# A routed-expert layer: experts ranked by load, tiles sized by rank, tokens and weights gathered through index tables

**Trace summary.** How to read it: one execution, slowest core, us unless ns; L and a number is a source line. 1 busy time by engine, 2 the same in 40 slices (tenths; PEclk the granted TensorE clock), 3 DMA queues, 4 the chain that set the end, 5 groups by cost and what they waited for, 6 DMA issues and landing times. The chain is left out here.

```text
span 1588.3 us, 31547 instructions; the slowest of 8 cores (1556.5 to 1588.3 us)
## 1 busy us (share of the span) xinstructions
PE 1287.3 (81%) x11134; PEld 700.9 (44%) x11134; DVE 694.2 (44%) x1518; ACT 809.4 (51%) x1086; POOL 307.8 (19%) x412
## 2 busy tenths in 40 slices
PE   1899998999899799967787876988299999999600
PEld 0444444566556444434444443665244444444200
DVE  2566653555555621135556462444122222222278
ACT  2244438899898422259999987443022222222122
POOL 0233331111111111111111111133401110001161
PEclk9999998999999899979899988988599999999855
DMA  9433306899798546459899997543499999999397
GB/s 187 109 116 121 107 1 102 105 118 115 102 117 107 84 48 72 66 74 113 108 115 114 119 109 123 186 157 121 139 290 264 284 305 307 301 299 309 130 305 319
DMA packets 145230, 248.92 MB, mean 157 GB/s; under 512 B 78000, under 2 KB 85040, under 8 KB 137904
## 3 DMA queue, kind: packets, MB, share of 16 engines
q0 software_dynamic: 52608, 117.48, 43.3%
q1 hardware_dynamic: 92464, 129.35, 31.0%
HBM read 234.22 MB, written 121.63 MB: 224 GB/s over the span
## 5 line engine op out<-in xcount | busy, mean ns | idle before, releaser
L208 PE MATMUL pair<-s_QT,s_KT 64*128 64x256 bf16 (+1 forms) x2304 | 237.5, 282 | 56.0 <-ACT s_PTf L189 39.4
L189 ACT ACTIVATE s_PT<-pair 128x1024 bf16<-128x1024 f32 (+1 forms) x288 | 263.3, 1030 | 25.7 <-PE pair L208 25.0
L189 ACT ACTIVATE s_PTf<-pair 128x1024 bf16<-128x1024 f32 (+1 forms) x288 | 264.6, 1031 | 18.6 <-PE pair L208 16.8
L659 PE MATMUL bank<-s_V,s_PT 128*128 128x129 bf16 x2240 | 183.6, 226 | 16.5 <-issue 10.7
L659 PEld LDWEIGHTS bank<-s_V,s_PT 128*128 128x128 bf16 x2240 | 132.4, 100 | 78.7 <-issue 78.3
L896 PE MATMUL bank<-s_Vp,s_PTf 128*128 128x65 bf16 x2240 | 127.0, 201 | 16.2 <-DVE s_PTf L199 11.1
L1270 DVE TENSOR_TENSOR s_aT<-s_sg,pair 128x512 bf16<-128x512 f32 x64 | 44.0, 687 | 219.5 <-PE pair L146 219.5
L208 PEld LDWEIGHTS pair<-s_QT,s_KT 64*128 64x128 bf16 x2304 | 79.6, 95 | 119.9 <-issue 89.0
L896 PEld LDWEIGHTS bank<-s_Vp,s_PTf 128*128 128x128 bf16 x2240 | 91.1, 101 | 82.7 <-issue 82.2
L146 PE MATMUL bank<-s_Otok,s_hT 128*128 128x512 bf16 x512 | 122.4, 383 | 0.0
L1265 ACT ACTIVATE s_sg<-pair 128x512 f32<-128x512 f32 x64 | 38.2, 597 | 163.4 <-PE pair L146 163.4
(11 more groups left out here) (181 smaller groups left out, 1810.2 us busy)
## 6 DMA issues: line engine op xcount, KB each, us to landing
ys_scratch<-s_ysb POOLq DMA_DIRECT2D x64, 512.0 KB, 11.9
s_Otok<-xb SPq DMA_DIRECT2D x32, 512.0 KB, 4.0
xs_scratch<-zeros SPq DMA_DIRECT2D x64, 256.0 KB, 7.0
wg_scratch<-wg POOLq DMA_DIRECT2D x64, 256.0 KB, 7.1
wu_scratch<-wu POOLq DMA_DIRECT2D x64, 256.0 KB, 7.3
wd_scratch<-wd POOLq DMA_DIRECT2D x64, 256.0 KB, 8.1
s_wdb<-wd_scratch SPq DMA_DIRECT2D x16, 1024.0 KB, 13.5
s_xc<-xb SPq DMA_DIRECT2D x16, 512.0 KB, 4.0
```

The lines of the kernel that those rows point to most:

```text
L189: e.activation(out=PT[:, g % RING, :].rearrange("p (z n) -> p z n", z=2)[:, :, 0:n], in_=pairs[g % 2][:, :].rearrange("p (z n) -> p z n", ...
L208: mm = e.matmul(out=banks[2 * (g % 2) + z][:, k * 256:(k + 1) * 256 - q0], lhsT=KT[64 * z:64 * z + 64, st["d"], kb * 128:(kb + 1) * 128], ...
L659: mm = e.matmul(out=banks[4 + 2 * (u % 2) + z][:, q * 129:(q + 1) * 129], lhsT=PT[:, g % RING, at0:at0 + 128], rhs=V[:, st["kb"] + k, st[" ...
```

**Starting point.**

- runs: median 1594.31 us, 1587.02 to 1596.18 (3 runs)
- the profiled execution: 1589.86 us, span of its slowest core (core 5) 1588.3 us
- spans of the eight cores: 1556.5 to 1588.3 us
- PE, DVE, ACT, POOL busy on core 5: 81%, 44%, 51%, 19% of the span
- bytes moved by core 5: 248.92 MB in 145230 packets

**Computes.**

```python
x = x + jnp.concatenate([o_d, o_f], axis=-1) @ w_out[l]
hm = _rmsnorm(x, norm_ffn_g[l]).reshape(B * S, D)          # D = 1024
...
g_probs = softmax(hm @ wg_r + bg_r); g_w, g_idx = top_k(g_probs, 1)      # 1 of 4 groups
sel = expert logits of that group; top_v, top_i = top_k(sel, 2)          # 2 of its 4 experts
weights = g_w * softmax(top_v)
combine = sum(one_hot(expert_ids, 16) * weights)
for e in range(16):
    a = silu(hm @ w_gate[e]) * (hm @ w_up[e])              # 1024 -> 512
    y = y + combine[:, e:e+1] * (a @ w_down[e])            # 512 -> 1024
x = x + y
return _rmsnorm(x, norm_final_g)
```

**Modification.** The order of the experts, their room, and the way in which rows reach them are changed.

- **Ranks with room.** On each core the experts are sorted by their load. Rank `r` has `ROOM[r]` slots, 512 for the heaviest down to 224, 5248 in all (46 tiles, the last of a rank cut short) instead of 8192 (64 tiles).
- **Index tables.** `place` now also writes, for four tiles, one-hot factors `who` and `where`; PE multiplies them (`tell`) to a table of which token sits in which slot (`keep_table`). `order_experts` computes ranks, the rows of each rank's weights (`widx`), and a selection `pick` by which PE turns the table into `ids`, token numbers by tile of slots. Slots that no token took hold token 0.
- **Gathers.** POOL gathers weights (`weight_rows`, 128 rows of 8 KB) and tokens (`token_rows`, 128 rows of 2 KB from `hm_scratch`, 32 to 96 in short tiles), into four buffers `xg`. The scatters, the zeros and the transposing DMAs are gone.
- **Turning on PE.** PE turns each gathered tile (`turn_x`, 8 transposes into bank 7), DVE copies it to `xgT` (`keep_x`). The down projection therefore has three banks instead of four.
- **Queues.** The stores of `ysb` move from POOL's queue to SP's; all gathers are on POOL's.
- **The shares** of the two experts (`dve_shares`, `act_shares`) move from the end of `c1` to the start of `c2`, behind the first four turned tiles.
- `ovf` is set when a rank's load exceeds its room. By the counts above the tightest rank of any core (core 4) has 13 slots to spare.

```diff
-NSLOT = NEXP * CAP
-NJ = CAP // 128
+ROOM = [512, 448, 448, 384, 384, 352, 320, 320, 288, 288, 288, 256, 256, 256, 224, 224]
+TILES = [(n + 127) // 128 for n in ROOM]
+FIRST = [sum(TILES[:r]) for r in range(NEXP + 1)]
...
+            def weight_rows(e, w_d, r, out, landed):
+
+                e.indirect_dma_start(out=out[:].rearrange("p a b -> p (a b)"), out_offset=None, in_=w_d[:, :],
+                                     in_offset=bass.IndirectOffsetOnAxis(ap=widx[:, r:r + 1], axis=0),
+                                     bounds_check=bcreg, oob_is_err=False).then_inc(landed, 16)
+
+            def token_rows(e, t):
+
+                m = slot_tile(t)[2]
+                e.indirect_dma_start(out=xg[t % 4][0:m, :], out_offset=None, in_=hm_d[:, :],
+                                     in_offset=bass.IndirectOffsetOnAxis(ap=ids[0:m, t:t + 1], axis=0),
+                                     bounds_check=bcreg, oob_is_err=False).then_inc(xg_in[t % 4], 16)
...
@@ block c1, gpsimd @@
-                            if tk >= 6 and tk % 4 == 2:
-                                scatter(tk // 4 - 1)
-                        scatter(3)
-                        e.wait_ge(scattered, 16 * 32)
+                        e.wait_ge(widx_ok, 1)
+                        weight_rows(e, wgb_d, 0, wg0, w0_in[0])
+                        weight_rows(e, wub_d, 0, wu0, w0_in[1])
+                        for i in range(4):
+                            e.wait_ge(hm_out[i], 16 * 4)
+                        e.wait_ge(ids_ok, 1)
+                        for t in range(4):
+                            token_rows(e, t)
...
@@ block c1, vector, place(m) and the end @@
+                            step(e.tensor_tensor(out=hit[:], in0=iota[:, 0:64].unsqueeze(1).broadcast_to([128, 8, 64]),
+                                                 in1=q8.broadcast_to([128, 8, 64]), op=ALU.is_equal))
+                            e.tensor_scalar(out=who[:, :, 0:64], in0=hit[:], scalar1=pcol, scalar2=None, op0=ALU.mult)
...
+                            e.tensor_tensor(out=where[:], in0=iota[:].unsqueeze(1).broadcast_to([128, 8, 128]),
+                                            in1=r8.broadcast_to([128, 8, 128]), op=ALU.is_equal).then_inc(located, 1)
...
+                        keep_table(2)
                         choose(3)
+                        order_experts()
                         place(3)
...
+                        room_left()
+                        keep_table(3)
+                        e.wait_ge(picked, 1)
+                        e.tensor_copy(out=ids[:], in_=banks[2][:, 64:64 + NT]).then_inc(ids_ok, 1)
...
@@ block c2, sparse_sp @@
-                        e.dma_start_transpose(out=xgT[ex % 2][:], in_=xs_d[ex * CAP:(ex + 1) * CAP, :]).then_inc(xgT_in[ex % 2], 16)
-                        sp_weights(e, sp, ex, 8, 8)
...
+                        e.dma_start(out=ys_d[row:row + m, :], in_=ysb[t % 4][0:m, :]).then_inc(ys_out[t % 4], 16)
...
@@ block c2, sparse_pool @@
+                    def weights(r):
+                        b2 = r % 2
+                        if r >= 2:
+                            e.wait_ge(sp["gated"], 8 * (r - 1))
+                        weight_rows(e, wgb_d, r, wgb[b2], sp["wg_in"][b2])
+                        weight_rows(e, wub_d, r, wub[b2], sp["wu_in"][b2])
+
+                    def down_weights(r):
+                        if r >= 2:
+                            e.wait_ge(sp["downed"], 2 * FIRST[r - 1])
+                        weight_rows(e, wdb_d, r, wdb[r % 2], sp["wd_in"][r % 2])
+
+                    down_weights(0)
+                    for r in range(1, NEXP):
+                        for t in range(FIRST[r], FIRST[r + 1]):
+                            e.wait_ge(xg_turned, t - 3)
+                            token_rows(e, t)
+                        weights(r)
+                        down_weights(r)
...
@@ block c2, sparse_pe @@
+                    def turn_x(t):
+                        m = slot_tile(t)[2]
+                        e.wait_ge(xg_in[t % 4], 16 * (t // 4 + 1))
+                        if t >= 1:
+                            e.wait_ge(xgT_ok, t)
+                        pTv = banks[7].bitcast(BF16)
+                        for c in range(8):
+                            last = e.transpose(out=pTv[:, c * 128:c * 128 + m], in_=xg[t % 4][0:m, c * 128:(c + 1) * 128],
+                                               identity=identb[0:m, 0:m])
+                        last.then_inc(xg_turned, 1)
...
+                        pe_gate_up(e, sp, b2, ft, r * 4 + ft, ROOM[r], lambda c: xgT[b2][:, c, 0:ROOM[r]])
```

More of the change, by code:

```diff
@@ L18 @@
 CAP = 512
-NSLOT = NEXP * CAP
-NJ = CAP // 128
-OVF_AT = float(CAP)
+ROOM = [512, 448, 448, 384, 384, 352, 320, 320, 288, 288, 288, 256, 256, 256, 224, 224]
+TILES = [(n + 127) // 128 for n in ROOM]
+FIRST = [sum(TILES[:r]) for r in range(NEXP + 1)]
+NT = FIRST[NEXP]
+ROW = [sum(ROOM[:r]) for r in range(NEXP + 1)]
+NO_TILE = 999.0
 LAG = 3
@@ L40, in other_qtiles, with slot_tile @@
     return js
+def slot_tile(t):
+    r = max(r for r in range(NEXP) if FIRST[r] <= t)
+    j = t - FIRST[r]
+    return r, j, min(128, ROOM[r] - 128 * j)
 def own_tile(tk):
@@ L156, in turn_weights @@
             cols = slice(1024 * part, 1024 * part + 1024)
[L157 to L165, removed]
+            e.dma_start(out=dst[ex * 128:(ex + 1) * 128, cols], in_=w[ex][:, cols]).then_inc(turned16[ex], 16)
         def x_rows(n):
@@ L1191, in rank, with tell @@
                             last.then_inc(ranked, 1)
+                        def tell(m):
+                            e.wait_ge(located, m + 1)
+                            for k in range(8):
+                                last = e.matmul(out=banks[3][:, 256:384], lhsT=who[:, k, :], rhs=where[:, k, :],
+                                                start=(k == 0), stop=(k == 7))
+                            last.then_inc(tabled, 1)
                         turn_o(0)
@@ new lines, in sparse_sp @@
+                def sparse_sp(e):
+                    for t in range(NT):
+                        r, j, m = slot_tile(t)
+                        row = ROW[r] + 128 * j
+                        e.wait_ge(sp["y_v"], t + 1)
+                        e.wait_ge(sp["y_a"], t + 1)
+                        e.dma_start(out=ys_d[row:row + m, :], in_=ysb[t % 4][0:m, :]).then_inc(ys_out[t % 4], 16)
+                    e.wait_ge(sp["downed"], 2 * NT)
+                    e.dma_start(out=gbn, in_=g_fin.broadcast_to([128, 1024])).then_inc(g_in, 16)
@@ L1603, in _perm, with _ranking @@
     return p.reshape(128, 512).astype(ml_dtypes.bfloat16)
+def _ranking():
+    p = np.arange(128)
+    rk = np.zeros((128, 354), np.float32)
+    rk[:, 0] = p
+    rk[:, 1] = np.where(p < 64, 1.0, 128.0)
+    rk[:, 2:18] = np.arange(16)
+    tile = np.full((128, 16, 16), 0.0, np.float32)
+    for q in range(128):
+        ex, j = q % 64 // 4, q % 4
+        for r in range(16):
+            tile[q, r, ex] = FIRST[r] + j if j < TILES[r] else NO_TILE
+    rk[:, 18:274] = tile.reshape(128, 256)
+    rk[:, 274:290] = ROOM
+    rk[:, 290:306] = ROW[:16]
+    rk[:, 306:322] = 128 * np.arange(16)
+    rk[:, 322:338] = 15 - np.arange(16)
+    rk[:, 338:354] = np.arange(16)
+    return rk
 def prep(inputs):
```

429 lines of the change are left out of this document (264 added, 165 removed).

**Predicted.** Among the experts PE, at its peak, set the pace with DMA also full. Experts -74.0, loop ahead +2.7, way to the first gate matmul +4.5 sum to -66.8 us: 1594.3 becomes 1528 us, range 1503 to 1566.

**Outcome.** The edit saved 5.5% of the run time.

The changed kernel takes 1508.19 us (median of 4 runs, 1505.42 to 1510.68), the kernel before 1595.24 (4 runs); ratio 0.9447, 95% interval 0.9411 to 0.9484. The profiled execution took 1506.86 us (span of its slowest core, 7: 1504.9), against 1589.86: 83.0 us less, where the prediction had 66.8.

The account below looks back on a forecast made before the run.

Parts of the forecast that it names:

- PE paces: Rival: among the experts DMA gets 350 or more, so PE sets the pace; experts 244 to 254 us, 1501 to 1512; chance 0.17.
- PE's side of the experts: Experts: matmuls of n columns cost n / 2.4 + 2.5 ns; with turning, PE needs 241 us against 331.5.
- covered: Experts: DVE's added copy of a turned tile, 683 ns every 5 us or so, hides on an engine busy 27 of 100 us.
- DMA paces the smaller ranks: Experts: at 320 GB/s a core, DMA sets the pace from 384 slots down; ranks sum to 263.8 us.
- the hot row: Experts: the 1152 empty slots all gather token 0; repeated reads of one row add 6 us.
- the loop: Stage ahead of the experts: DVE's waits for `s_xc` give -5.7, `place` and `tell(2)` add work; sum +2.7 us.
- the way from the last `choose`: Ahead of the experts, to the first gate matmul: 27.0 us becomes 31.5, +4.5, with about 3 for barrier and branch.
- The rest: Attentions and end: removing the zeros (16.8 MB) gives 0, as no engine waits for them; the end also changes by 0.
- DMA is dearer: Rival: among the experts gathers get only 275 to 300 GB/s; experts 286 to 308 us, 1542 to 1564; chance 0.20.
- Slower: Rival: gathers on one software queue stay at 217 GB/s; experts 389 us, kernel 1645; chance 0.06.
- no change: Rival: among the experts, the same time as before, at 245 to 255 GB/s; chance 0.03.
- the dense path: Rival: one rank overflows and 64 rounds of 20.7 us replace 345.6 among the experts; about 2570 us; chance 0.01.

Follow-up runs that it names:

- the run with spread rows: Changed kernel, but empty slots gather the token numbered like their row in the tile, not token 0: 1511.07 us, ratio 0.9452 (0.9302 to 0.9602).

**Why the prediction was right, and the step that failed.**

- **The number.** 1508 lies inside the range but below the forecast's own 1518 to 1540, in the band of the rival "PE paces" (1501 to 1512), whose experts of 244 to 254 us did not come. It is the sum of two misses: the attentions gave 23 us that stood at nothing, and the experts and the way to them gave 10 less than forecast. That these stayed inside the range is in part luck.
- **PE's side of the experts** held: n / 2.4 + 2.5 ns (3.03 us for 16 x 448), turns 0.45, ranks of 23.76 us at 512 once the bank wait of 1.1 is counted. That wait was missed ("covered": I looked at DVE's load, not at two turns in a row); in the change only two ranks have four tiles after the first, 2.1 us.
- **That DMA paces the smaller ranks** held: waits for weights come from rank 7 on (I said 3), 18.5 us in all. The experts came out at 275.9 on the slowest core and 277.1 in the mean, not 271.6. The mis-sized term is the hot row: 6 us forecast, 11.3 measured. Without it the sum gave 263.8 + 1.8 = 265.6, and the run with spread rows measured 265.8. That agreement owes something to chance: its rate was 315, not 320, and the slower clock behind some waits was not counted.
- **Ahead of the experts**: the loop took 2.0 us more on core 7 than on core 5 before (2.7 forecast), and the way from the last `choose` 8.1 more (4.5). Of the 5.35 us of before, 2.4 were POOL's wait for landings, which I took off; it came back, longer, inside POOL's drain, since the gathers must land as well: 5.9 us on core 7, not 3.
- **The step that failed** stands in "The rest": "The zeros (16.8 MB in the attentions) go; no engine waits for them: 0." No engine waited by a semaphore. PE waited all the same, for its instructions, in waits that no semaphore ended, and these were in a row that I had shown: the group of narrow matmuls in the earlier trace rows has 16.5 us idle before it, 10.7 of them "issue". With the zeros back the attentions are 24.8 us longer and these waits 20.7; with half of them 4.1 and 4.0. This is why the kernel is faster than 1528, and it covers up the 8 us that the experts fell short.
- **The rivals.** "DMA is dearer" had its rate (297 GB/s), for the reason of the hot row and not of gathers as such, but not its experts of 286 to 308 us. "Slower", "no change" and "the dense path" did not occur. "PE paces" is nearly what the kernel does after the hot row and some bytes are gone (PE at 0.95, DMA at 0.85).

**What to carry to other kernels.**

Of any transfer removed or added, wanted by nobody or not, ask how full it leaves the DMA engines while it runs and what stands behind it; here the price came at shares of 0.77 to 0.92. Read the waits without a releaser on the engine with the most instructions, and lay them beside the instruction packets in the queues. Where a wait for landings is taken out at the end of a block, look whether the drain there still waits. Padding has a price in reads as well as in work: send empty slots nowhere, or to different rows. When narrower tiles leave PE less to do for the same weights, count bytes for each rank, since the smallest ranks are the first to wait.

**What the runs showed of the hardware that I had not expected.**

- Stores that nobody waits for made the attentions longer by 0, 4.1 and 24.8 us at 0, 32 and 64 stores of 256 KB, with the mean DMA share at 0.72, 0.82 and 0.91. The time lies mostly in waits of PE (1.5, 5.5 and 22.2 us) that end 0.8 to 2.6 us after a 16 KB packet of q8. The Trainium skill (Runtime: NRT & Kernel Launch, Instruction fetch mechanics) says that an engine's instructions come in blocks of 16 KiB over a DMA queue of its own and that the cost is mostly hidden. The 16 KB packets of q8 agree; that it is mostly hidden holds in these runs at 0.72 and not at 0.91.
- Reading one row of 2 KB 1152 times instead of 128 different rows cost 11.3 us among the experts, 4096 times 17 us with room for 512 slots at every rank.
- After a wait of 2.02 us for weights PE ran at a granted clock of 0.58 for the next group: 4.01 us for 16 matmuls that take 2.17. After others of up to 3.8 us it stayed at 1.00; 22 of 51 were followed by a slower group.
- POOL's drain at the end of the block lasted until 0.29 us after the landing of its last gather, though no semaphore wait for it stands there.
